# A two-layer decoder trunk: loads and adaLN columns of a layer behind the last left out, and the next layer's subkeys and two weight chunks loaded at another time

**Trace summary.** One profiled execution on the slowest core, in us unless ns is written; L12 is line 12 of the kernel. 1 busy time (PEld: TensorE's weight loads), 2 busy tenths in 40 slices (PEclk: granted clock), 3 DMA queues, 4 the chain that ended last, 5 costly groups with the idle time before them and its releaser, 6 DMA issues.

```text
span 1881.6 us, 18314 instructions
## 1 busy us (share of the span) xinstructions
PE 1534.5 (82%) x6060; PEld 915.2 (49%) x6060; DVE 1402.4 (75%) x3392; ACT 584.2 (31%) x1322; POOL 513.1 (27%) x564
## 2 busy tenths in 40 slices
PE   1989899887787788787888999998778688777786
PEld 0978889333333333333367889963333233333332
DVE  5889899877767777765578989997777776767555
ACT  2445544322222122122244555522212212212221
POOL 0000003433333333333300000234333333333330
PEclk9999999988898989989999999999998999998989
DMA  8665778999999999999947668699999999999994
GB/s 349 227 222 187 257 247 365 418 421 422 421 421 421 421 421 421 422 421 421 421 179 239 192 214 285 265 414 421 421 422 421 421 421 421 422 421 421 422 422 194
DMA packets 104639, 675.73 MB, mean 359 GB/s; under 512 B 12000, under 2 KB 12128, under 8 KB 32352
## 3 DMA queue, kind: packets, MB, share of 16 engines
q0 software_dynamic: 80640, 587.24, 76.4%
q1 hardware_dynamic: 23904, 87.32, 13.3%
HBM read 673.46 MB, written 1.05 MB: 358 GB/s over the span
## 4 chain that ended last, share of the span: by engine, by line
DMA 45%; PE 32%; DVE 17%; ACT 2%; issue 2%; SPq 1%; DVEq 0%; ACTq 0%
DMA big<-pairs,big 22%; DMA late<-pairs,big 21%; PE yac L623 13%; PE acc L406 11%; DVE big L1079 2%; DVE big L925 2%; DVE wsp L385 2%; DVE late L1079 2%; DMA big<-ada_pairs 2%; PE pg L406 2%; PE acc L506 1%; PE yac L585 1%; SPq L432 1%; ACT big L777 1%; DMA big<-ada 1%
## 5 line engine op out<-in xcount | busy, mean ns | idle before, releaser
L623 PE MATMUL yac<-big 128*128 128x512 f32 x1184 | 565.3, 631 | 132.1 <-ACT big L777 132.1
L623 PE MATMUL yac<-late,big 128*128 128x512 f32 x864 | 433.9, 657 | 119.9 <-ACT big L777 119.9
L623 PEld LDWEIGHTS yac<-big 128*128 128x128 f32 x1184 | 232.7, 202 | 456.3 <-issue 269.1
L1265 POOL DMA_INDIRECT big<-pairs,big x296 | 284.6, 961 | 432.0 <-PE yac L623 391.4
L623 PEld LDWEIGHTS yac<-late,big 128*128 128x128 f32 x864 | 176.5, 210 | 374.3 <-issue 208.9
L1265 POOL DMA_INDIRECT late<-pairs,big x216 | 202.7, 938 | 380.7 <-PE yac L623 329.9
L406 PE MATMUL acc<-hs,wsp 128*128 128x256 f32 x2208 | 285.8, 288 | 0.0
L406 PEld LDWEIGHTS acc<-hs,wsp 128*128 128x128 f32 x2208 | 272.8, 194 | 7.3 <-issue 6.5
L1079 DVE CUSTOM_DVE_ANT_0 big<-big,acc 128x1024 f32<-128x1024 f32 x148 | 179.0, 1219 | 116.2 <-DMA big<-pairs,big 116.0
L768 ACT ACTIVATE big<-big 128x4 f32<-128x4 f32 (+1 forms) x138 | 28.3, 205 | 715.5 <-DVE big L1079 715.5
L777 ACT ACTIVATE big<-con,big 128x128 f32<-128x128 f32 x512 | 164.7, 390 | 247.4 <-DVE big L1094 247.2
(11 more groups left out here) (148 smaller groups left out, 1162.4 us busy)
## 6 DMA issues: line engine op xcount, KB each, us to landing
raw<-stream SPq DMA_DIRECT2D x140, 512.0 KB
big<-ada_pairs POOLq DMA_DIRECT2D x48, 1024.0 KB, 7.2
big<-ada SPq DMA_DIRECT2D x16, 512.0 KB, 15.3
big<-pairs,big POOLq DMA_INDIRECT x296, 21.5
late<-pairs,big POOLq DMA_INDIRECT x216, 22.3
big<-subkeys SPq DMA_DIRECT2D x2, 1024.0 KB, 13.2
x<-xT SPq DMA_DIRECT2D x1, 1024.0 KB, 7.1
outT<-big SPq DMA_DIRECT2D x1, 1024.0 KB, 3.9
```

What stands on the lines that cost most here:

```text
L623: mm = pe.matmul(yac[:, 2 * t + w, :], diag(n), row(n)[:, D + w * 512:D + (w + 1) * 512], start=(n % (SLOTS // TT) == 0), stop=(n % (SLOTS ...
L1265: g.indirect_dma_start(row(n), None, pairs, bass.IndirectOffsetOnAxis(ap=col(Q_IDX + n).bitcast(U32), axis=0)).then_inc(row_in[n % RING], 16)
```

**Timings so far.**

| | before |
|---|---|
| median of three runs | 1884.69 us (1884.15 to 1887.4) |
| the profiled execution | 1883.45 us, its span 1881.6 us |
| busy: PE, VectorE, ScalarE, GpSimd | 1534.5, 1402.4, 584.2, 513.1 us |
| HBM read | 673.46 MB |
| chunk loads (raw<-stream) | 140 of 512 KB |
| adaLN loads (big<-ada_pairs) | 48 of 1024 KB, two columns each |
| subkey loads | 2 of 1024 KB |
| gathered rows (pairs) | 512 |
| chain that ended last | DMA 45%, PE 32%, DVE 17% |

**Reference program.**

```python
def peer_ffn(h, w_q, sub_keys, u, v):
    q = (h @ w_q).reshape(B, S, PEER_HEADS, 2, PEER_HALF)
    sk = jnp.einsum('bshpd,hpnd->bshpn', q, sub_keys)
    top_s, top_i = lax.top_k(sk, PEER_TOPK)
    ...
    best_s, best_pos = lax.top_k(cand_s, PEER_TOPK)
    expert_idx = jnp.take_along_axis(cand_i, best_pos, axis=-1)
    gates = jax.nn.softmax(best_s, axis=-1)
    ...
    act = jax.nn.gelu(jnp.einsum('tkd,td->tk', jnp.take(u, ic, axis=0), hc), approximate=False)
    return jnp.einsum('tk,tkd->td', gc * act, jnp.take(v, ic, axis=0))

for l in range(DEPTH):          # DEPTH = 2, D = 1024, 256 tokens
    mod = c_act @ ada_w[l] + ada_b[l]
    shift1, scale1, gate1, shift2, scale2, gate2 = jnp.split(mod, N_MOD, axis=-1)
    h = rms_norm(x, norm1_g[l]) * (1.0 + scale1) + shift1
    ...                         # projections, two attentions, gates, branches
    x = x + gate1 * (merged @ w_out[l])
    h2 = rms_norm(x, norm2_g[l]) * (1.0 + scale2) + shift2
    x = x + gate2 * peer_ffn(h2, peer_wq[l], peer_subkeys[l], peer_u[l], peer_v[l])
return rms_norm(x, final_g)
```

**Change tried.** The last layer no longer loads four chunks for a layer behind it and no longer loads or computes its 16 adaLN columns of that layer. For the first layer, the next layer's chunks 0 and 1 are loaded where they were; chunks 2 and 3 are loaded when the last gathered row has landed, and with the order of SyncE's queue everything behind them comes later too. The second layer's subkeys are loaded behind its chunk 12. Chunk 2 is split after the modulation of the next layer's input, not within the last picks. The changes in the host's arrays only drop the padding that the left-out loads read.

```diff
+        def ada_columns(L):
+
+            return N_ADA if L + 1 < depth else N_ADA2
+
...
+            sp.dma_start(par[:, :], params[0, :, :]).then_inc(params_in, 16)
+            sp.dma_start(col(B_SUB, 2 * CH), subkeys[0, :, :]).then_inc(subkeys_in, 16)
             for L in range(depth):
-
-                if L:
-                    sp.wait_ge(topk_done, L * UNITS)
-                sp.dma_start(par[:, :], params[L, :, :]).then_inc(
-                    params_in, 16)
-                sp.dma_start(col(B_SUB, 2 * CH), subkeys[L, :, :]).then_inc(
-                    subkeys_in, 16)
-                for i in range(SPLITS // 4):
-                    for c in range(4):
-                        load_next(L, RAW + c, i)
+                for n in range(RAW, SPLITS):
+                    load_next(L, n)
+                    if L and n == M_QB:
+                        sp.dma_start(col(B_SUB, 2 * CH), subkeys[L, :, :]).then_inc(subkeys_in, 16)
+                if L + 1 < depth:
+                    load_next(L, SPLITS)
+                    load_next(L, SPLITS + 1)
+
+                    sp.wait_ge(topk_done, (L + 1) * UNITS)
+                    sp.dma_start(par[:, :], params[L + 1, :, :]).then_inc(params_in, 16)
+
+                    rows_landed(sp, L, SLOTS - 1)
+                    load_next(L, SPLITS + 2)
+                    load_next(L, SPLITS + 3)
...
                 modulated(L, 0)
+                if L:
+                    act_high(act, L, 2)
...
-                    if L + 1 < depth and GROUP_OF[g][1] == SLOTS - 4:
-                        act.wait_ge(slot_done, nth(L, SLOTS, SLOTS - 7))
-                        act_high(act, L + 1, 2)
...
             def ada_next(L, a):
 
+                if a >= ada_columns(L):
+                    return
...
                 source(L, 0, 0)
+                if L:
+                    dve_low(dve, L, 2)
...
-                dve.wait_ge(ada_free, nth(L, N_ADA, N_ADA))
+                dve.wait_ge(ada_free, nth(L, N_ADA, ada_columns(L)))
...
-                            if GROUP_OF[g][1] == SLOTS - 2:
-                                dve_low(dve, L + 1, 2)
...
-                for a in range(0, N_ADA, AP):
+                for a in range(0, ada_columns(L), AP):
                     load_ada(a)
```

**Effect.** The edit hardly moved the run time (-0.39%).

The changed kernel takes 1877.41 us in the median of 10 runs (1874.21 to 1880.79), against 1884.78 us for the kernel before in the same comparison: a ratio of 0.9961, 95% interval 0.9948 to 0.9974, or 7.4 us with 4.9 to 9.8 us as bounds. That is faster, as forecast, but 5.9 us short of the predicted 1871.5 us and just above its range. The profiled execution took 1874.21 us, its span 1872.4 us.

The account below looks back on a forecast made before the run. The prediction took the DMA engines to bound both gathers: 6.7 us saved in the first layer, 7 us in the second, less 0.5 us, make 13.2 us off 1884.69. It forecast 1871.5 us, 8 in 10 between 1866.5 and 1877.

Parts of the forecast that it names:

- the second layer's subkeys, 1.05 MB taken out of the first layer's gather: First layer's gather: the subkeys leave a stretch running at what the DMA engines move, saving 2.5 us.
- chunks 4 and 5 of the next layer queue behind the last gathered row: End of the first layer's gather: these loads no longer run beside the last rows, saving 1.7 us.
- bytes taken out of such a stretch should shorten it nearly one for one: Gather beginnings, taken as DMA-saturated: two moved chunks save 2.5 us in the first layer, four dead chunks 5.0 in the second.
- adaLN columns left out of the output projection: Second layer's output projection: VectorE no longer sets the pace, PE at 2.87 us a chunk then limits; about 2 us saved.
- the last two columns of the query stage: Second layer before the first picks: VectorE is free 2.3 us earlier, counted only as letting freed DMA time be used.
- chunk 2 split later and the subkeys loaded in the second layer: Cost after the modulation: later split, and subkeys sharing the engines with the second layer's loads; charged 0.5 us.
- the two terms at the beginnings: Beginnings of both gathers: 2.5 us for chunks 2 and 3 in the first layer, 5.0 us for four dead chunks in the second.

**Why the prediction was half right.**

The main cause of the measured outcome: bytes shortened the kernel only where the first layer's gather was bound by the DMA engines, behind the first row that waits for a freed buffer (the first reissued row). There 1.05 MB of subkeys left the gather, and two chunk loads no longer run beside its last rows. From the issue of the first reissued row to VectorE's dot product of the last row the first layer took 619.1 us before and 615.2 us after. With these changes to the first layer alone, and the second layer's dead chunks and adaLN columns kept, the kernel ran at 0.9977 of the time before (0.9967 to 0.9987), some 4.3 us less. The 3.1 MB that left the beginnings of the two gathers gave nothing that the runs can time, though they were counted at 7.5 us of the 13.2; that is the main reason why 7.4 us came of the change and not 13.2.

- Step: the second layer's subkeys, 1.05 MB taken out of the first layer's gather, 2.5 us. Held: with them put back alone that stretch grew by 2.2 us.
- Step: chunks 4 and 5 of the next layer queue behind the last gathered row, 1.7 us. Held: with the wait for that row taken away alone, the last product came 3.69 us behind the one before it, as before the change, against 2.47 us with it. The stretch grew by 4.4 us, of which two chunks that then also ran within the gather are 2.5 us by their transfer, so the tail was worth some 1.9 us. The Trainium skill's page "DMA: Bandwidth & Descriptors" (Issuing engines are not separate DMA queues) says that transfers issued by different engines run on the same 16 DMA engines and interleave. The trace agrees: loads issued by SyncE held up rows issued by GpSimd, by 1.2 us for the last one.
- Step that failed: "bytes taken out of such a stretch should shorten it nearly one for one", applied to the beginning of both gathers, where four dead chunks were put at 5.0 us and two moved ones at 2.5 us. With only the second layer's dead chunks and adaLN columns left out, the ratio to the kernel before was 1.0002 (0.9993 to 1.0011). The DMA share of 1.01 ahead of the first reissued row was read as rows waiting for the engines. In fact the rows there wait to be issued, on PE finishing with the buffers under the split weights and then adding the first row, and the dead chunks filled a gap. Without them DMA moved 2.15 MB less than it could, which is their 2.10 MB. With four put back it was full again and the stretch behind it took 616.0 us against 615.5; with twelve it took 625.6 us, so eight of the twelve cost their 10 us. The two moved chunks of the first layer were not put back alone, so for them this is argued from the trace: it shows the same gap (258 GB/s in 6 us, 386 before), and the time from the norm to the first reissued row was 71.3 us before and between 70.3 and 71.7 us in four traces with the new first layer; no gain of 2.5 us is in that.
- Step that failed: adaLN columns left out of the output projection, about 2 us. From the start of the low parts of its input to the norm behind it took 28.25 us before and 27.83 us after, 0.4 us, and 27.95 us with the columns put back into the kernel after (with four dead chunks). A step of VectorE with a column was 2.67 us and a chunk of PE is 2.88 us, so VectorE was already the faster of the two but for one wait of 1.60 us. That VectorE set the pace there was a misreading.
- Step: the last two columns of the query stage, 2.3 us of VectorE ahead of the first picks, counted at nothing by themselves. From the norm to the first reissued row the second layer took 71.3 us before and 70.4 us after, but the first layer, which keeps these columns, took between 70.3 and 71.7 us in traces of this case. So a gain of 0.9 us is not shown.
- Step: chunk 2 split later and the subkeys loaded in the second layer, charged with 0.5 us. The time from the last product to the next layer's first norm is 10.2 us before and 10.4 us after, and the dense part behind it is no longer than before, so no cost of this kind shows. The first of these times went up to 11.8 us in other traces, and to 11.5 us in one with the first layer as before, so half a microsecond could hide in it.

The predicted sum without the two terms at the beginnings is 13.2 - 7.5 = 5.7 us, and with 0.4 in place of 2 us for the projection 4.1 us. The 7.4 us measured have 4.9 to 9.8 us as bounds, and the changes to the first layer alone 2.4 to 6.2 us, so about 5 us fit both. In the profiled pair the spans lie 9.2 us apart; of that 1.8 us are in code that the change doesn't touch, ahead of it, and 2.65 us in the second layer's dense part. Beyond the 0.4 us of the projection these 2.65 us lie in two places where PE starts again after standing still, and which vary as much between traces of the same code, as the last section shows. So no gain of the change is shown there.

**What to carry to other kernels.**

A DMA share of 1.0 says that the engines are busy, not that anything waits for them: before counting a byte's transfer as time, look at what releases the issue of the next wanted transfer. Where issues wait for buffers, other loads can fill the gap: here 2.1 MB fitted into it and lengthened the stretch behind it by 0.55 us; behind that point a chunk of 512 KB cost its whole transfer, 1.25 us. In this kernel speculative loads for the next stage are best put into that gap, as the kernel before did, and kept away from the last rows of a stage, where two of them delayed the end by some 1.9 us.

**What the runs showed of the hardware.**

PE's first 32 matrix products of a layer took 5.3 to 6.8 us in the traces of this case, in the three shown here the longer, the lower the granted clock. The second layer's stretch of the first 7.5 us of PE work, behind 3 us in which PE was idle, in the kernel before:

```profile
961.33:964.33 3.00, 0.00 (x0) 0.01 (x1) 2.96 (x5) 0.64 (x2) 0.00 (x0) 0.87 0.00 0
964.33:971.83 7.50, 7.48 (x40) 7.50 (x41) 7.49 (x17) 3.61 (x8) 0.00 (x0) 0.60 0.10 9
```

in the kernel after:

```profile
957.87:965.37 7.50, 7.47 (x51) 7.50 (x52) 7.50 (x17) 5.59 (x11) 0.00 (x0) 0.79 0.06 7
```

and in the kernel after with twelve dead chunks behind the second layer, whose code there is that of the kernel after:

```profile
959.89:967.39 7.50, 7.48 (x43) 7.50 (x44) 7.50 (x17) 4.61 (x10) 0.00 (x0) 0.64 0.05 5
```

At a mean of 0.60 the chip granted about the lower of its two levels (1.2 of 2.4 GHz) for most of the stretch, and the first 32 products took 6.73 us; at 0.79 they took 5.46 us, and at 0.64, with the same code, 6.43 us. So 1.3 us of the difference between two profiles can come from one such restart.

A second place lies some 40 us on, where PE stands idle twice, for 2.3 to 2.9 us and for 3.5 to 3.6 us. PE's groups of 24 products ahead of it and behind it, in the kernel before:

```profile
1006.99 3.13 PE L406 MATMUL acc<-hs,wsp 128*128 128x256 f32 x24
1017.94 4.72 PE L406 MATMUL acc<-hs,wsp 128*128 128x256 f32 x24
```

in the kernel after:

```profile
999.27 3.13 PE L410 MATMUL acc<-hs,wsp 128*128 128x256 f32 x24
1009.75 4.21 PE L410 MATMUL acc<-hs,wsp 128*128 128x256 f32 x24
```

and in the kernel after with twelve dead chunks:

```profile
1002.26 3.13 PE L410 MATMUL acc<-hs,wsp 128*128 128x256 f32 x24
1013.39 4.46 PE L410 MATMUL acc<-hs,wsp 128*128 128x256 f32 x24
```

From the start of the first group to the end of the second it is 15.67, 14.69 and 15.59 us: 0.98 us less after than before, and 0.90 us more again with the same code. The two places and the 0.4 us of the output projection make up the 2.65 us by which the second layer's dense part differs between the profiles before and after.

Single runs of the kernel before ranged from 1880.2 to 1889.5 us.
